# Attention loop in 64-row tiles, with the output projection's halves at round boundaries

## The diff under test

The order of the loop is turned: 64 rounds of 128 queries, the four heads of a query tile in turn, each with 4 groups of 4 key tiles. The values' matmuls take the two halves of 64 key rows as two tiles, which add into two PSUM banks of their own, and VectorE adds the banks into SBUF at the end of a round. From round 8 on, each round holds half an accumulation of an output half tile (4 of its 8 steps), in 64-row tiles too, in two more banks; 28 of the 32 half tiles are done so, and the last 4 after the loop in 128-row tiles. Residual, squares, final norm and store of the output tiles 0 to 12 run in the loop on VectorE, GpSimd and the DMA queue; the row factor there is a power on GpSimd instead of a logarithm and an exponential on ScalarE. There are five exponential buffers instead of three, eleven residual buffers instead of sixteen, and the last query tile's head norm goes over VectorE and ScalarE.

```diff
@@ -25,8 +25,12 @@
 LN_EPS = 1e-5
 LAM_INIT = 0.2
 VW = 130
-NP = NT // 2
-NG_ITERS = 32 * NP
+NR = 4 * NT
+NGRP = 4 * NR
+NE = 5
+NXR = 11
+LAG = 8
...
+        def scores(c):
+            r, h, t = c // 4, c // 4 % 4, c // 16
+            if c >= 2:
+                pe.wait_ge(s_e, c - 1)
+            for i in range(4):
+                kt = 4 * (c % 4) + i
                 for j in range(2):
-                    ins = pe.matmul(PA[:, 2 * (g % 2) + j, kp * 256:(kp + 1) * 256],
+                    ins = pe.matmul(PS[:, 2 * (c % 2) + j, i * 128:(i + 1) * 128],
                                     lhsT=KT[64 * j:64 * j + 64, h, kt * 128:(kt + 1) * 128],
-                                    rhs=QT[64 * j:64 * j + 64, h, q8 * 256:(q8 + 1) * 256], start=True, stop=True,
+                                    rhs=QT[64 * j:64 * j + 64, h, t * 128:(t + 1) * 128], start=True, stop=True,
                                     skip_group_check=True)
             ins.then_inc(s_sc, 1)
...
+        def values(c):
+            r, h = c // 4, c // 4 % 4
+            if c == 0:
+                pe.wait_ge(s_ya, 14)
+            if c % 4 == 0 and r > 0:
+                pe.wait_ge(s_dc, 2 * r)
+            pe.wait_ge(s_e, c + 1)
+            for i in range(4):
+                kt = 4 * (c % 4) + i
                 for j in range(2):
-                    for q2 in range(2):
-                        ins = pe.matmul(PB[:, 2 * st + q2, j * 256:j * 256 + 129],
-                                        lhsT=Eb[:, g % 3, j, kp * 256 + q2 * 128:kp * 256 + (q2 + 1) * 128],
-                                        rhs=Vg[:, kt, h, 0:129], start=(kt == 0 and j == 0), stop=(kt == NT - 1),
-                                        skip_group_check=True)
+                    for a in range(2):
+                        ins = pe.matmul(PS[:, 4 + a, j * 256:j * 256 + 129],
+                                        lhsT=Eb[64 * a:64 * a + 64, c % NE, j, i * 128:(i + 1) * 128],
+                                        rhs=Vg[64 * a:64 * a + 64, kt, h, 0:129], start=(kt == 0 and j == 0),
+                                        stop=(kt == NT - 1), skip_group_check=True)
             ins.then_inc(s_pv, 1)
+
...
+        def out_half(m):
+            k, t, hf = m // 2, m // 4, m // 2 % 2
+            if m == 0:
+                pe.wait_ge(d_wout, 16)
+                pe.wait_ge(s_ya, 16)
+            if m % 4 == 0:
+                pe.wait_ge(d_yt[t % 2], 16 * (t // 2 + 1))
+            if m % 2 == 0 and k > 0:
+                pe.wait_ge(s_res, k)
+            for ft in range(4 * (m % 2), 4 * (m % 2) + 4):
+                for a in range(2):
+                    ins = pe.matmul(PS[:, 6 + a, :], lhsT=yT[64 * a:64 * a + 64, ft, t * 128:(t + 1) * 128],
+                                    rhs=wout[64 * a:64 * a + 64, ft, hf * 512:(hf + 1) * 512], start=(ft == 0),
+                                    stop=(ft == 7), skip_group_check=True)
+            if m % 2 == 1:
+                ins.then_inc(s_po, 1)
+
...
+        for r in range(NR):
+            scores(4 * r + 2)
+            if r >= LAG:
+                out_half(r - LAG)
+            scores(4 * r + 3)
+            values(4 * r)
+            values(4 * r + 1)
+            if r + 1 < NR:
+                scores(4 * r + 4)
+            values(4 * r + 2)
+            if r + 1 < NR:
+                scores(4 * r + 5)
+            values(4 * r + 3)
+        pe.wait_ge(s_e, NGRP)
+        for k in range(NK, 2 * NT):
+            out_group(k)
...
+        def add_halves(r):
+            dve.wait_ge(s_pv, 4 * r + 4)
+            if r >= 2:
+                dve.wait_ge(s_dr, 5 * (r // 2))
+            low, high = [PS[:, 4 + a, :].rearrange("p (j c) -> p j c", j=2)[:, :, 0:129] for a in range(2)]
+            acc = ob[:, r % 2, :, 0:129]
+            dve.tensor_copy(out=acc, in_=low).then_inc(s_dc, 1)
+            dve.wait_ge(s_dc, 2 * r + 1)
+            dve.tensor_tensor(out=acc, in0=high, in1=acc, op=ALU.add).then_inc(s_dc, 1)
+
...
+        def residual(k):
+            t, hf = k // 2, k % 2
+            part = xr[t][:, hf * 512:(hf + 1) * 512]
+            dve.wait_ge(s_po, k + 1)
+            if k == 0:
+                dve.wait_ge(d_xr, 16 * NXR)
+            if t >= NXR and hf == 0:
+                dve.wait_ge(d_xq[t - NXR], 16)
+            if k < NK:
+                dve.tensor_tensor(out=part, in0=PS[:, 6, :], in1=part, op=ALU.add).then_inc(s_ra, 1)
+                dve.wait_ge(s_ra, k + 1)
+                dve.tensor_tensor(out=part, in0=PS[:, 7, :], in1=part, op=ALU.add).then_inc(s_res, 1)
+            else:
+                dve.tensor_tensor(out=part, in0=PS[:, k - NK, :], in1=part, op=ALU.add).then_inc(s_res, 1)
+
...
+        for b in range(1, NR + 1):
+            add_halves(b - 1)
+            if b % 4 == 1 and b > 4:
+                head_sum((b - 5) // 4)
+            if b % 4 == 2 and b > 4:
+                head_scale((b - 6) // 4)
+            if b % 2 == 1 and b > LAG:
+                residual((b - LAG - 1) // 2)
+            if b % 2 == 0:
+                combine(b // 2 - 1)
+            if b % 4 == 0 and b >= LAG + 4 and b < NR:
+                row_squares((b - LAG - 4) // 4)
+            if b == NR - 1:
+                last_sum(0)
+        last_sum(1)
+        last_gate(0)
...
-            square(sr)
-            tail(sr)
+        pool.wait_ge(d_fg, 16)
+        for t in range(NT - 1):
+            square(t)
+            if t >= 2:
+                row_factor(t - 2)
+            head_factor(t)
+            gate(t)
+            if t >= 2:
+                final_norm(t - 2)
 
...
```

More of the change, by code:

```diff
@@ L27 @@
 VW = 130
-NP = NT // 2
-NG_ITERS = 32 * NP
+NR = 4 * NT
[3 more added lines that the diff above has]
+LAG = 8
+NK = (NR - LAG) // 2
 def build():
@@ L107, in build @@
     wpw, _ = sb("wpw", [128, NGR, 512], BF16, at=W_at + 8192)
-    Eb, _ = sb("Eb", [128, 3, 2, 512], BF16, at=Z_at + 16384)
-    at_t, _ = sb("at_t", [128, 2, 4, 128], F32, at=Z_at + 22528)
-    at_o, _ = sb("at_o", [128, 2, 4, 128], F32, at=Z_at + 26624)
+    Eb, _ = sb("Eb", [128, NE, 2, 512], BF16, at=Z_at + 16384)
+    at_t, _ = sb("at_t", [128, 4, 128], F32, at=Z_at + 26624)
+    at_o, _ = sb("at_o", [128, 2, 4, 128], F32, at=Z_at + 28672)
+    ob, _ = sb("ob", [128, 2, 2, 130], F32, at=Z_at + 32768)
     yb, _ = sb("yb", [128, NT, 512], BF16, at=sga_at)
@@ L113, in build @@
     fgB, _ = sb("fgB", [128, D], F32, at=u2_at + 12288)
[L114 to L121, removed]
+    junk5, _ = sb("junk5", [128, D], BF16, at=Z_at + 34880)
+    xr_at = ([Z_at + 4096 * i for i in range(4)] + [Wc_at, Wc_at + 4096, W_at, W_at + 4096]
+             + [u2_at + 4096 * i for i in range(3)])
+    xr = [sb("xr%d" % t, [128, D], F32, at=xr_at[t % NXR])[0] for t in range(NT)]
+    PS = nc.alloc_psum_tensor("PS", [128, 8, 512], F32)
+    PA = PS[:, 0:4, :]
+    PB = PS[:, 4:8, :]
+    PBb = PS[:].bitcast(BF16)[:, 4:8, :]
     pe, act, dve, pool, sp = nc.tensor, nc.scalar, nc.vector, nc.gpsimd, nc.sync
@@ L131, in build @@
     d_xr, d_o = sem("d_xr"), sem("d_out")
-    d_xq = [sem("d_xq%d" % i) for i in range(3)]
+    d_xq = [sem("d_xq%d" % i) for i in range(NT - NXR)]
+    d_ot = [sem("d_ot%d" % i) for i in range(NT - NXR)]
     s_xtp, s_pj, s_cm, s_sm, s_pw, s_sc, s_pv, s_po = [
@@ L142, in build @@
     s_nrm = sem("dve_headnorm")
-    d_yq = [sem("d_yq%d" % i) for i in range(4)]
+    d_yt = [sem("d_yt%d" % i) for i in range(2)]
+    s_dc, s_ra, s_ssq, s_l15, s_n15 = [
+        sem("dve_" + n) for n in ("halves", "addlow", "rowsq", "lasthead", "lastgate")]
+    s_a15 = sem("act_lasthead")
+    s_hg, s_frs, s_fin, s_pout = [sem("pool_" + n) for n in ("hgain", "frs", "fin", "out")]
     s_mem, s_rs, s_add, s_cb, s_sq, s_hrs, s_tail = [
@@ L298, in scores @@
                                     lhsT=KT[64 * j:64 * j + 64, h, kt * 128:(kt + 1) * 128],
-                                    rhs=QT[64 * j:64 * j + 64, h, q8 * 256:(q8 + 1) * 256], start=True, stop=True,
+                                    rhs=QT[64 * j:64 * j + 64, h, t * 128:(t + 1) * 128], start=True, stop=True,
                                     skip_group_check=True)
             ins.then_inc(s_sc, 1)
[L303 to L312, removed]
-                for j in range(2):
-                    for q2 in range(2):
-                        ins = pe.matmul(PB[:, 2 * st + q2, j * 256:j * 256 + 129],
-                                        lhsT=Eb[:, g % 3, j, kp * 256 + q2 * 128:kp * 256 + (q2 + 1) * 128],
-                                        rhs=Vg[:, kt, h, 0:129], start=(kt == 0 and j == 0), stop=(kt == NT - 1),
-                                        skip_group_check=True)
-            ins.then_inc(s_pv, 1)
@@ L321, in prog_pe, with out_group @@
+        def out_group(k):
+            t, hf = k // 2, k % 2
+            if hf == 0:
+                pe.wait_ge(d_yt[t % 2], 16 * (t // 2 + 1))
+            for ft in range(8):
```

(194 more changed lines are left out.)

3 lines of the change are left out of this document (removed).

## The computation

```python
h = rmsnorm(x, norm_g)                         # x: (8, 2048, 1024) float32
p = h @ w_in                                   # 3584 columns: a_val, a_glu, a_gate, q, k, v, b_gate
y_a = conformer_conv_branch(a_val, a_glu) * silu(a_gate)      # 512 channels
# differential attention, 4 heads, two q/k halves of 64, values of 128:
w = softmax(q1 k1^T / 8) - lam * softmax(q2 k2^T / 8)
o = rmsnorm(w @ v, head_g) * (1 - lam_init)    # norm of each head's 128 values
y_b = o * silu(b_gate)                         # 512 channels
x = x + concatenate([y_a, y_b]) @ w_out        # w_out: 1024 x 1024
return rmsnorm(x, final_norm_g)
```

## Baseline

| what | us |
|---|---|
| median of 3 runs (lowest, highest) | 580.49 (580.47, 582.14) |
| the profiled execution, span of its slowest core | 579.7 |
| spans of the 8 cores in it | 574.6 to 579.7 |
| TensorE matmul busy | 547.9 (95%) |
| TensorE weight load busy | 297.9 (51%) |
| ScalarE busy | 346.6 (60%) |
| VectorE busy | 260.3 (45%) |
| GpSimd busy | 152.2 (26%) |

### One profiled run, no edit

How to read it: one execution, slowest core, us unless ns; L and a number is a source line. 1 busy time by engine, 2 the same in 40 slices (tenths; PEclk the granted TensorE clock), 3 DMA queues, 4 the chain that set the end, 5 groups by cost and what they waited for, 6 DMA issues and landing times.

```text
span 579.7 us, 12937 instructions; the slowest of 8 cores (574.6 to 579.7 us)
## 1 busy us (share of the span) xinstructions
PE 547.9 (95%) x4754; PEld 297.9 (51%) x4784; DVE 260.3 (45%) x475; ACT 346.6 (60%) x461; POOL 152.2 (26%) x164
## 2 busy tenths in 40 slices
PE   0799999999999999999989999999999999999995
PEld 0355444444444444444556666666666666664442
DVE  1477121353357896595323332222233333337766
ACT  2464211221100022692879999999999999964444
POOL 2232000046667876000012222222222222221000
PEclk9999999999999999999989999999999999999998
DMA  8976946150307358005891000000000001144334
GB/s 162 283 246 103 213 107 110 36 92 1 74 0 158 85 89 107 0 1 167 181 231 80 3 1 2 2 3 3 1 2 3 1 3 38 38 139 154 146 145 181
DMA packets 25052, 49.15 MB, mean 85 GB/s; under 512 B 11936, under 2 KB 16160, under 8 KB 23712
## 3 DMA queue, kind: packets, MB, share of 16 engines
q1 hardware_dynamic: 21440, 36.73, 21.0%
q0 software_dynamic: 3264, 11.54, 12.9%
q10 hardware_dynamic: 288, 0.07, 0.1%
HBM read 43.07 MB, written 8.39 MB: 89 GB/s over the span
## 4 chain that ended last, share of the span: by engine, by line
PE 55%; ACT 34%; issue 6%; DMA 3%; DVE 1%; ACTq 1%; POOL 0%; DVEq 0%; POOLq 0%
ACT Eb L410 33%; PE PA L196 24%; PE PA L203 10%; PE PA L343 5%; PE PB L241 5%; PE PB L343 4%; DMA wsl<-w_in 3%; PE PB L315 2%; PE PA L284 1%; PE PB L284 1%; PE PA L297 1%; PE PB L173 1%; ACTq L409 1%; PE PB L247 1%; PE PB L249 0%
## 5 line engine op out<-in xcount | busy, mean ns | idle before, releaser
L410 ACT ACTIVATE Eb<-PA 128x1024 bf16<-128x1024 f32 x256 | 235.6, 1119 | 15.3 <-PE PA L297 15.1
L315 PE MATMUL PB<-Vg,Eb 128*128 128x129 bf16 x2048 | 161.6, 222 | 2.2 <-issue 1.9
L315 PEld LDWEIGHTS PB<-Vg,Eb 128*128 128x128 bf16 x2048 | 117.0, 98 | 56.5 <-issue 56.4
L196 PE MATMUL PA<-hT,wsl 128*128 128x512 bf16 x628 | 137.7, 379 | 0.6
L297 PE MATMUL PA<-QT,KT 64*128 64x256 bf16 x1024 | 101.3, 272 | 1.5 <-ACT Eb L410 1.1
L196 PEld LDWEIGHTS PA<-hT,wsl 128*128 128x128 bf16 x640 | 62.6, 98 | 75.7 <-issue 0.4
L203 PE MATMUL PA<-wsl,hT 128*128 128x512 bf16 x241 | 57.3, 387 | 5.3 <-DMA wsl<-w_in 3.6
L562 DVE RECIPROCAL small<-PB 128x4 f32<-128x4 f32 x32 | 5.8, 183 | 117.6 <-PE PB L315 117.6
L697 POOL TENSOR_TENSOR at_t<-at_o 128x512 f32<-128x512 f32 x16 | 16.6, 1039 | 152.3 <-DVE at_o L570 152.3
L297 PEld LDWEIGHTS PA<-QT,KT 64*128 64x128 bf16 x1024 | 36.4, 93 | 30.3 <-issue 3.4
L387 ACT ACTIVATE csq<-cT 128x512 bf16<-128x512 f32 x16 | 10.1, 630 | 58.8 <-DVE cT L529 57.0
(11 more groups left out here) (90 smaller groups left out, 487.4 us busy)
## 6 DMA issues: line engine op xcount, KB each, us to landing
xf<-x SPq DMA_DIRECT2D x16, 512.0 KB, 20.5
xr<-x SPq DMA_DIRECT2D x16, 512.0 KB, 9.6
out<-xr SPq DMA_DIRECT2D x15, 512.0 KB, 2.6
wsl<-w_in POOLq DMA_DIRECT2D x7, 1024.0 KB, 11.7
u<-uT SPq DMA_DIRECT2D x32, 64.0 KB, 4.0
QT<-yt SPq DMA_DIRECT2D x16, 128.0 KB, 5.9
KT<-yt SPq DMA_DIRECT2D x16, 128.0 KB, 2.3
wpw<-w_pw POOLq DMA_DIRECT2D x4, 512.0 KB, 7.0
```

The lines of the kernel that those rows point to most:

```text
L196: ins = pe.matmul(PA[:, g % 4, :], lhsT=wsl[:, slot, dt, col * 128:(col + 1) * 128], rhs=hT[:, dt, tc * 512:(tc + 1) * 512], start=(dt == ...
L315: ins = pe.matmul(PB[:, 2 * st + q2, j * 256:j * 256 + 129], lhsT=Eb[:, g % 3, j, kp * 256 + q2 * 128:kp * 256 + (q2 + 1) * 128], rhs=Vg[: ...
L410: act.activation(out=Eb[:, g % 3, :, :], in_=PA[:, 2 * (g % 2):2 * (g % 2) + 2, :], func=AF.Exp, scale=0.125).then_inc(s_e, 1)
```

## Forecast, written ahead of the run

ScalarE's exponentials were taken to bound the loop: end near 517 us, plus 2 to 5 us lost, then 20 to 23 us behind it instead of 63. About 40 us saved gave 541 us, range 532 to 566.

## Measured

Run time went up by 2.4%.

| | before | after |
|---|---|---|
| median, us (lowest, highest) | 581.32 (580.47, 583.41) | 595.90 (592.94, 596.66) |
| profiled execution, slowest core, us | 579.7 | 595.1 |
| attention loop, first exponential's start to last one's end, median of the 8 cores, us | 236.9 | 288.4 |
| behind the loop, slowest core, us | 62.9 | 24.1 |

The change makes the kernel slower: ratio 1.0244, 95% interval 1.021 to 1.0278. The stage behind the loop became 39 us shorter, the loop 51 us longer.

A forecast was written before the change was run, and what follows sets the result against it.

The forecast's parts named there:

- The stage behind the loop: After the attention loop: last drain and head norm, transposing DMA, tile 15's projection and the end take 20 to 23 us for 63.
- The lower clock: Tile 15's projection behind the loop: 3.5 us, or 7 us if the clock falls in the wait.
- the transposing DMA: Behind the loop, ahead of the last projection: an estimated 4 us.
- the last drain and head norm: Behind the loop, the last round's drain and head norm: an estimated 6 us.
- TensorE's work in a round: In the attention loop: 4 x 0.67 + 0.88 = 3.56 us against 3.68 for four exponentials; fits narrowly.
- the feared case: Half-height weight loads do not overlap; round about 4.8 us, TensorE-bound loop some 300 us, kernel near 600; slower overall: 0.11.
- The gap of 0.21 us: In the loop, weight loading idles 0.21 us at a group's switch between scores and values; with all tiles at 64 rows it should go.
- The step that failed: 28 of 32 projection half tiles cost nothing in the loop if TensorE's round stays inside four exponentials, 3.68 us.
- 2 to 5 us of loss: In the attention loop: an estimated 2 to 5 us lost where TensorE's narrow margin breaks.
- VectorE's added work: In a round of the loop: two added VectorE passes, about 0.42 us each, fit as well.

## Review

### Why the prediction was wrong

The prediction put 28 of the 32 half tiles of the output projection into idle time of TensorE in the attention loop and forecast 541 us; the kernel takes 595.9 us. Its terms follow one by one:

- **The stage behind the loop**: 20 to 23 us for 63 were forecast, and 24.1 came. The lower clock was foreseen as the dearer case: TensorE stood 6.6 us for the transposing DMA, the granted clock fell to half (1.2 GHz) meanwhile, and the last 16 matmuls took 6.4 us instead of 3.5. Two estimates missed in opposite directions, so the sum is closer than its terms: the last drain and head norm took 9.3 us, not 6, and the transposing DMA 2.4, not 4. Part of the first is a VectorE square of 0.43 us that took 2.29 beside GpSimd's final norm.
- **TensorE's work in a round**: 3.56 us forecast, 3.60 measured. Weight loads of half the height overlap (16 in 0.51 us), so the feared case, a loop bound by TensorE and a kernel near 600 us, did not come; that the time is near 600 us is a coincidence. The gap of 0.21 us between the weight loads of scores and values is gone. The Trainium skill (TensorEngine Tiling (Array Packing), Key Properties) says that a change of the tiling mode drains the engine. The trace agrees, since the gap went with the change between 64-row and 128-row tiles.
- **The step that failed**: that the half tiles "cost nothing as long as TensorE finishes a round inside four exponentials", with 2 to 5 us of loss. The loop became 51.5 us longer. That a sum of busy times fits into the pace says nothing of waits that run in a ring. Scores go into one of two pairs of banks, and a pair is free only when its exponential is done; so an exponential, the next scores, the half accumulation, scores, two groups of values, scores and an exponential follow one another. That ring takes 3.94 us, 0.27 above four exponentials, some 16 us in the 60 rounds behind the first four. With the next round's scores moved ahead of the second values an undisturbed round took 3.82 to 3.91 us; what holds it there seems to be the adding of the two halves, which was not tested by itself.
- **VectorE's added work**: the passes that add the halves take 0.43 us each, as forecast, but that they "fit as well" failed. The sums now lie in SBUF, so the combine reads SBUF alone, where it read PSUM before, and GpSimd's gate and final norm run beside it. A pass of 0.35 us took 1.06 to 1.20, the next round's values waited about 1.5 us, and one round in four took 5.6 us: some 1.6 us more in 12 query tiles and under 1 us more in the two before them, in which no final norm runs yet, about 21 us in all. With GpSimd's four passes cut to 8 columns these rounds took 3.94 us and the kernel 584.2 us.
- **Instructions for TensorE**: not in the sum at all. The 64-row form alone, put into the kernel before, cost 9.4 us; its loop became 11 us longer, 10 of them in the first 24 groups, where the DMA engines are busy.

So the main cause is the loop, which grew from 236.9 to 288.4 us. Counted in the traces from exponential to exponential, about 21 us are the rounds in which VectorE's steps run beside GpSimd, 16 the ring on TensorE, 8 the first four rounds (24.2 us instead of 15.9), and 7 what other rounds take above 3.94 us (median of the cores): 52 for 51.5 us. The last two, 15 us, hold the stops of TensorE for instructions (those that end just behind a packet make up 3.7 to 11.6 us a loop) and the time at the lower clock; what each of these costs was not separated. The shares do not come back one by one: with GpSimd's passes cut the slow rounds lost nearly all of their excess, but the kernel only 12 us, since the other rounds then took 16 instead of 7 us above 3.94 and stopped more often for instructions; with the changed order too it lost 16 us (579.9 us). What makes a fetch late was not settled: with an eighth of the output weight loaded, the first 16 groups got back 3 of the 8 us lost there, and the loop as a whole 0.8.

By the Trainium skill (SBUF — State Buffer, Who interferes with whom and Summary: rules for kernel authors) a VectorE instruction with two SBUF inputs contends with a GpSimd one that reads SBUF, and the later one is blocked until the other has finished. That bears on the largest share. The 2.29 us square agrees, ending 0.28 us behind GpSimd's pass. The 1.20 us combine does not: it ended 1.6 us ahead of GpSimd's pass of 2.88 us. It is held up, but not always to the end; the measurement decides.

### What to carry to other kernels

Before filling idle time of an engine inside a saturated loop, follow the ring of waits from one of the pacing engine's instructions to the next and add its links; a sum of busy times that fits is not enough. When a drain is moved from PSUM to SBUF, look at what GpSimd runs at that moment. And count instructions: the same columns in tiles of half the height double them (12 matmuls in a group of the loop became 24), and TensorE may then stop for instructions where DMA is busy.
